# A mixture-of-experts block on eight cores: VectorE copies two weight pieces ahead of the multiplication instead of behind the first result tile

## The chip, the cores and the metric

One Trainium2 chip, 8 cores, one sequence of the batch on each core. A core has TensorE (PE), VectorE (DVE), ScalarE (ACT), GpSimd (POOL) and SyncE (SP), which run their own instruction streams and meet at semaphores. The metric is the device time of the slowest core in microseconds, the median of several executions.

## The reference, cut to what matters

A decoder block: two mixers share an input and an output projection, then each token goes to two of 32 SwiGLU experts, then a final norm. The change lies in the expert part:

```python
gu = xblk @ w_gate_up[e]               # 128 tokens x 2048  @  2048 x 1024
g, u = jnp.split(gu, 2, axis=-1)
return (jax.nn.silu(g) * u) @ w_down[e]   # 128 x 512  @  512 x 2048
...
y = yb.reshape(n_pad, d) * buf_gate[:, None].astype(h.dtype)
out = jnp.zeros((t, d), h.dtype).at[buf_tok].add(y)
```

## The kernel before, in words

The first 1209 us of a core's time hold the modulation vectors, the mixers, the output projection and the routing. The last 150 us add the two results of each token and normalise. Between them the experts run.

The expert part goes through NU = 66 units of up to 128 rows of one expert. Units 0 to 5 use the first three experts, whose weights are kept in SBUF beforehand. The 60 units from NSU = 6 on are places: the place of a unit has an index list (`widx`), made on the chip from the router's counts, that says which expert's weights to fetch. 29 experts share the 60 places. A place of the same expert as the one before it has indices out of bounds and fetches nothing, so about half of the places move no weights; how often an expert has two, three or four places in a row depends on its count of tokens.

An expert's weights are six pieces of 128 x 4096 elements: 0 to 3 are gate and up, 4 and 5 are down. GpSimd fetches each by an indirect DMA that casts float32 to bfloat16 into a staging tile `kept[0][i]` (`pool_weights`, L1097). VectorE copies it from there into one of two homes, `kept[1]` or `kept[2]` in turn (`dve_copy`, L1190), because the staging tile must hold the expert for the place after, should that be a repeat. The next fetch into staging tile i waits for that copy (semaphore `copied[i]`), and the copy waits for the landing (`w_in_place[i]`) and for the home to be free (`ring_free`: TensorE has finished with the place two before).

One round r of the loops does, on each engine and in this order:

- GpSimd (`pool_moe`): fetches of pieces 0 and 1 of place r+1; the scatter of results of unit r-2 (L1103); one index table (L1074); the gather of the tokens of unit r+5 (L1085); fetches of 4 and 5 of place r; fetches of 2 and 3 of place r+1. All of them go through one software queue.
- TensorE (`pe_moe`): gate and up of unit r (L1253, 32 matmuls, 8 for each piece), the transposes of the next tokens (L1240), down of unit r-1 (L1275, 16 matmuls in four tiles, three PSUM banks), the transposes of unit r's activation (L1262). Down's fourth tile waits for VectorE's first result, and these last transposes wait for VectorE's multiplication.
- ScalarE: SiLU (L1178) and the copies out of the transposes.
- VectorE (`dve_moe`): copies of pieces 2 and 3 of place r; the multiplication silu(g) * u of unit r (L1212); the first of four result tiles of unit r-1 (L1200, read from PSUM and scaled); copies of 0 and 1 of place r+1; result tiles 1 to 3; copies of 4 and 5 of place r.

SyncE's loads for the last part of the kernel wait for the last copies of pieces 0 and 1 (L1146) and of 2 to 5 (L1154).

Of the kernel before, what the change touches and what calls it, by code (L numbers as in the profile page):

```python
# [28 lines left out]
NSU = 2 * NSE  # L29
NDU = NE - NSE + (2 * S - (NE - NSE)) // UT  # L30
NU = NSU + NDU
# [82 lines left out]
def build():  # L114
# [42 lines left out]
    with es:  # L157
# [891 lines left out]
        with contextlib.ExitStack():  # L1049
# [17 lines left out]
            def home_of(u, i):  # L1067

                if u < NSU:
                    return kept[u // 2][i]  # L1070
                return kept[1 + u % 2][i]
# [84 lines left out]
            def ring_free(eng, u, i):  # L1156

                if i < 4:
                    eng.wait_ge(gu_done, u - 1)
                else:  # L1160
                    eng.wait_ge(dn_done, 4 * (u - 1))
# [25 lines left out]
            def dve_copy(u, i):  # L1187
                dve.wait_ge(w_in_place[i], 16 * (u - NSU + 1))
                ring_free(dve, u, i)
                dve.tensor_copy(out=home_of(u, i)[:], in_=kept[0][i][:]).then_inc(copied[i], 1)  # L1190

            def dve_result(u, og):
                d = 4 * u + og
                cs = slice(og * 512, (og + 1) * 512)
                if u == 0 and og == 0:
                    dve.wait_ge(gate2_in, 16)
                if u >= NY and og == 0:
                    dve.wait_ge(y_out[u % NY], 16 * (u // NY))
                dve.wait_ge(dn_done, d + 1)
                dve.scalar_tensor_tensor(out=ysb[u % NY][:, cs], in0=ps[3 + d % 3][:], scalar=tkf[:, u, 2:3], in1=gate2[:, cs],  # L1200
                                         op0=ALU.mult, op1=ALU.mult).then_inc(y_done, 1)

            def dve_moe():
                for r in range(NU + 1):
                    if NSU <= r < NU:
                        for i in (2, 3):
                            dve_copy(r, i)
                    if r < NU:
                        dve.wait_ge(silu_done, r + 1)
                        if r >= 1:  # L1210
                            dve.wait_ge(at_done, r)
                        dve.tensor_tensor(out=av[:], in0=sg[:], in1=ps[1][:], op=ALU.mult).then_inc(act_done, 1)  # L1212
                    if r >= 1:
                        dve_result(r - 1, 0)
                    if NSU <= r + 1 < NU:
                        for i in (0, 1):
                            dve_copy(r + 1, i)
                    if r >= 1:
                        for og in (1, 2, 3):
                            dve_result(r - 1, og)  # L1220
                    if NSU <= r < NU:
                        for i in (4, 5):
                            dve_copy(r, i)
# [67 lines left out]
            pool_moe()  # L1291
            act_moe()
            dve_moe()
            pe_moe()

# [141 lines left out]
```

## Time and profile before

| what | value |
|---|---|
| median of 3 runs | 2675.4 us (2672.74 to 2677.59) |
| the profiled execution | 2661.81 us |
| its span on the slowest core, core 5 | 2660.2 us |
| spans of the other cores | 2597.3 to 2650.2 us |
| busy on core 5 | PE 1873.5, DVE 1288.2, POOL 759.9, ACT 435.2 us |
| chain that ended last, DMA's share | 46%, of it the fetches of gate and up 33% |
| VectorE's copies, L1190 | 360, 432.6 us busy, mean 1232 ns |

Times are counted from the start of the core's span. The DMA share of a window is the mean busy share of the core's 16 DMA engines in it; it can come out a little over 1. The idle time in brackets is that of the engine ahead of the instruction, with what ended it.

### The profile page before, as it was taken

The numbers are of one execution on the slowest core, as the hardware profiler recorded it, in microseconds if no ns is written. First come the engines' busy times: TensorE is split into PE (matmuls) and PEld (weight loads), VectorE is DVE, ScalarE is ACT, GpSimd is POOL, SyncE is SP. The second block draws the span as 40 slices with busy tenths as digits, with TensorE's granted clock in tenths as the row PEclk, the third lists the DMA queues.
The fourth block names the chain that finished last, engine by engine and source line by source line (L and its number), as shares of the span: only waits on it lengthen the run. The fifth ranks groups of instructions, "written<-read, shape, count | busy, mean of one in ns | idle before, by whom it ended". The sixth has DMA issues, their size and how long they took to land.

```text
span 2660.2 us, 27879 instructions; the slowest of 8 cores (2597.3 to 2660.2 us)
## 1 busy us (share of the span) xinstructions
PE 1873.5 (70%) x9672; PEld 844.4 (32%) x9672; DVE 1288.2 (48%) x1742; ACT 435.2 (16%) x568; POOL 759.9 (29%) x705
## 2 busy tenths in 40 slices
PE   0247999999999988178666766673567666676633
PEld 0123444444444444033333322231233222233210
DVE  0145535333336776614544545442345454455588
ACT  1143121000001322121111111110011111111122
POOL 0000000000000011234555545542255555544300
PEclk9668999999999999588787878887787788788865
DMA  9898676877785678969999797899999999999498
GB/s 186 159 250 140 120 133 123 149 138 128 141 138 182 201 178 176 152 110 163 169 181 180 142 187 145 147 174 181 166 173 173 177 174 179 177 173 173 146 323 325
DMA packets 118086, 454.39 MB, mean 171 GB/s; under 512 B 51880, under 2 KB 55336, under 8 KB 71360
## 3 DMA queue, kind: packets, MB, share of 16 engines
q0 software_dynamic: 92560, 348.68, 74.6%
q1 hardware_dynamic: 25392, 103.94, 12.6%
q8 instruction: 82, 1.34, 0.2%
q14 instruction: 52, 0.43, 0.1%
HBM read 1098.49 MB, written 77.71 MB: 442 GB/s over the span
## 4 chain that ended last, share of the span: by engine, by line
DMA 46%; PE 31%; DVE 10%; issue 6%; POOL 4%; ACT 1%; another core or an unknown queue 1%; SPq 0%; DVEq 0%; POOLq 0%; ACTq 0%
DMA w<-w_gate_up,widx 33%; PE ps L931 24%; DVE w L1190 4%; DMA wa<-w_ada 4%; DMA yy<-y_scr 3%; PE ps L1253 3%; POOL w L1097 3%; DMA xb<-x 2%; DMA yf<-x 1%; PE ps L1275 1%; PE ps L891 1%; DMA w<-w_down,widx 1%; DMA list_scr<-recs,place 1%; DVE tq L800 1%
## 5 line engine op out<-in xcount | busy, mean ns | idle before, releaser
L1253 PE MATMUL ps<-w,hgT 128*128 128x512 bf16 x2112 | 621.8, 456 | 426.0 <-DVE w L1190 423.7
L1190 DVE COPY w<-w 128x4096 bf16<-128x4096 bf16 x360 | 432.6, 1232 | 349.7 <-DMA w<-w_gate_up,widx 278.9
L1253 PEld LDWEIGHTS ps<-w,hgT 128*128 128x128 bf16 x2112 | 224.8, 111 | 784.6 <-issue 643.2
L1097 POOL DMA_INDIRECT w<-w_gate_up,widx x240 | 258.1, 1076 | 511.9 <-DVE w L1190 448.0
L931 PE MATMUL ps<-h,wc 128*128 128x512 bf16 x1536 | 339.5, 382 | 0.0
L1275 PE MATMUL ps<-w,aT 128*128 128x512 bf16 x1056 | 243.1, 384 | 6.1 <-DVE w L1190 6.1
L931 PE MATMUL ps<-wo,yT 128*128 128x512 bf16 x1024 | 231.0, 385 | 1.2 <-DVE yT L675 1.2
L1212 DVE TENSOR_TENSOR av<-sg,ps 128x512 bf16<-128x512 f32 x66 | 45.4, 688 | 349.6 <-ACT sg L1178 349.6
L931 PEld LDWEIGHTS ps<-h,wc 128*128 128x128 bf16 x1536 | 148.6, 98 | 188.7 <-issue 21.2
L1200 DVE SCALAR_TENSOR_TENSOR ysb<-ps,tk,gate 128x512 bf16<-128x512 f32 x264 | 186.5, 745 | 36.1 <-PE ps L1275 34.5
L1178 ACT ACTIVATE sg<-ps 128x512 f32<-128x512 f32 x66 | 39.4, 598 | 987.0 <-PE ps L1253 987.0
L397 POOL DMA_DIRECT2D wa<-w_ada x64 | 34.5, 540 | 575.2 <-PE ps L891 553.7
L1097 POOL DMA_INDIRECT w<-w_down,widx x120 | 146.3, 1219 | 58.0 <-issue 30.9
L1275 PEld LDWEIGHTS ps<-w,aT 128*128 128x128 bf16 x1056 | 102.5, 100 | 118.6 <-issue 12.2
L931 PEld LDWEIGHTS ps<-wo,yT 128*128 128x128 bf16 x1024 | 99.7, 99 | 119.7 <-issue 10.8
L1168 ACT ACTIVATE hgT<-psT 128x1024 bf16<-128x1024 bf16 x132 | 127.8, 1023 | 60.0 <-PE psT L1240 59.5
L1103 POOL DMA_INDIRECT y_scr<-ysb,tk x66 | 98.8, 1498 | 91.1 <-DVE ysb L1200 60.5
L1240 PE MATMUL psT<-identb,hgr 128*128 128x128 bf16 x1056 | 84.7, 244 | 55.6 <-DMA hgr<-h_scr,tk 55.6
L931 PE MATMUL ps<-wv,h 128*128 128x512 bf16 x512 | 119.4, 394 | 5.9 <-DVE h L570 5.9
L891 PE MATMUL ps<-wa,cb 128*32 128x512 bf16 x512 | 45.7, 438 | 108.7 <-DMA wa<-w_ada 108.7
L666 DVE TENSOR_TENSOR pre<-ps,cT 128x512 f32<-128x512 f32 x32 | 22.2, 692 | 202.4 <-PE ps L931 202.4
L931 PE MATMUL ps<-h,wv 128*128 128x512 bf16 x512 | 115.5, 379 | 0.0
(174 smaller groups left out, 1549.3 us busy)
## 6 DMA issues: line engine op xcount, KB each, us to landing
wa<-w_ada POOLq DMA_DIRECT2D x64, 1024.0 KB, 10.5
xb<-x SPq DMA_DIRECT2D x16, 1024.0 KB, 7.1
x_scr<-xb SPq DMA_DIRECT2D x16, 1024.0 KB, 14.1
x1t<-x_scr SPq DMA_DIRECT2D x16, 1024.0 KB, 24.9
yy<-y_scr SPq DMA_DIRECT2D x16, 1024.0 KB, 26.2
out<-ft POOLq DMA_DIRECT2D x16, 1024.0 KB, 11.1
wc<-w_c POOLq DMA_DIRECT2D x8, 1536.0 KB, 11.5
w<-w_gate_up POOLq DMA_DIRECT2D x12, 1024.0 KB, 20.1
```

The costliest lines, as they stand in the source:

```text
L891: m = pe.matmul(ps[5][32 * g:32 * g + 32, :], lhsT=cb[:, 2 * (n % NAP) + kk, :], rhs=wa[slot][:, kk, g * 512:(g + 1) * 512], start=(n % NA ...
L931: m = pe.matmul(b[:], lhsT=lhsT, rhs=rhs, start=(k == 0), stop=(k == len(pairs) - 1))
L1097: pool.indirect_dma_start(out=kept[0][i][:, :], out_offset=None, in_=rows, in_offset=bass.IndirectOffsetOnAxis(ap=widx[:, u - NSU, i:i + 1 ...
L1103: pool.indirect_dma_start(out=y_d, out_offset=bass.IndirectOffsetOnAxis(ap=tk[:, u, 1:2], axis=0), in_=ysb[u % NY][:, :], in_offset=None, ...
L1168: act.activation(out=hgT[u % 2][:, 8 * hf:8 * hf + 8, :], in_=psT[:, hf * HALF:(hf + 1) * HALF].rearrange("p (k t) -> p k t", t=128), func ...
L1178: act.activation(out=sg[:], in_=ps[0][:], func=AF.Silu).then_inc(silu_done, 1)
L1190: dve.tensor_copy(out=home_of(u, i)[:], in_=kept[0][i][:]).then_inc(copied[i], 1)
L1200: dve.scalar_tensor_tensor(out=ysb[u % NY][:, cs], in0=ps[3 + d % 3][:], scalar=tkf[:, u, 2:3], in1=gate2[:, cs], op0=ALU.mult, op1=ALU.mu ...
L1212: dve.tensor_tensor(out=av[:], in0=sg[:], in1=ps[1][:], op=ALU.mult).then_inc(act_done, 1)
L1240: m = pe.transpose(out=psT[:, k * 128:(k + 1) * 128], in_=hg[u % NHG][:, k * 128:(k + 1) * 128], identity=identb[:])
L1253: m = pe.matmul(ps[half][:], lhsT=hgT[u % 2][:, 4 * i + k, :], rhs=w[:, k, half * DE:(half + 1) * DE], start=(i == 0 and k == 0), stop=(i ...
L1275: m = pe.matmul(ps[3 + d % 3][:], lhsT=aT[:, k, :], rhs=w[k // 2][:, k % 2, og * 512:(og + 1) * 512], start=(k == 0), stop=(k == KE - 1))
```

## The change

In each round VectorE copies pieces 0 and 1 of the next place right behind the copies of 2 and 3, ahead of the multiplication; the four result tiles then follow the multiplication without a copy between them. Nothing else is edited; the instructions and their number are the same.

```diff
                     if NSU <= r < NU:
                         for i in (2, 3):
                             dve_copy(r, i)
+                    if NSU <= r + 1 < NU:
+                        for i in (0, 1):
+                            dve_copy(r + 1, i)
                     if r < NU:
                         dve.wait_ge(silu_done, r + 1)
                         if r >= 1:
                             dve.wait_ge(at_done, r)
                         dve.tensor_tensor(out=av[:], in0=sg[:], in1=ps[1][:], op=ALU.mult).then_inc(act_done, 1)
                     if r >= 1:
-                        dve_result(r - 1, 0)
-                    if NSU <= r + 1 < NU:
-                        for i in (0, 1):
-                            dve_copy(r + 1, i)
-                    if r >= 1:
-                        for og in (1, 2, 3):
+                        for og in range(4):
                             dve_result(r - 1, og)
```

## Rows read from the trace of the kernel before

**Rows 1.** Span and mean granted TensorE clock of the two longest cores

```profile
core 5: 2660.2 us, clock 0.845
core 6: 2650.2 us, clock 0.846
```

**Rows 2.** Windows, core 5: start:end, length, busy per engine, clock, DMA share, GB/s

```profile
1209.00:2504.00 1295.00, 866.86 (x4129) 389.51 (x4126) 630.05 (x664) 184.98 (x242) 637.17 (x528) 0.81 0.94 169
1254.00:1295.00 41.00, 30.74 (x152) 14.14 (x151) 20.84 (x22) 6.62 (x9) 21.81 (x19) 0.79 1.01 169
1790.00:1910.00 120.00, 46.14 (x204) 19.68 (x205) 33.28 (x34) 9.29 (x12) 26.87 (x27) 0.70 1.02 180
```

**Rows 3.** Windows, core 5, where the DMA engines stand idle

```profile
1490.00:1515.00 25.00, 19.71 (x96) 8.70 (x94) 16.85 (x19) 3.62 (x5) 15.01 (x12) 0.86 0.36 64
1594.00:1619.00 25.00, 19.04 (x93) 8.48 (x91) 17.36 (x19) 3.62 (x5) 16.57 (x13) 0.86 0.36 77
1660.00:1677.00 17.00, 13.65 (x66) 6.27 (x67) 9.64 (x11) 3.03 (x4) 7.73 (x7) 0.80 0.20 39
1915.00:1922.00 7.00, 6.59 (x34) 2.91 (x32) 6.57 (x8) 0.94 (x2) 3.02 (x3) 1.00 0.57 100
2335.00:2341.00 6.00, 6.00 (x32) 2.87 (x31) 5.70 (x7) 0.83 (x2) 2.23 (x2) 1.00 0.58 93
2455.00:2505.00 50.00, 37.36 (x190) 16.94 (x187) 32.70 (x37) 7.84 (x11) 25.26 (x18) 0.90 0.33 96
```

**Rows 4.** Timeline, core 5, two repeats in a row: start, length, engine, line

```profile
1660.84 3.50 DVE L1190 COPY w<-w 128x4096 bf16<-128x4096 bf16 x3 [4.01 <-DMA w<-w_down,widx]
...
1665.98 0.99 POOL L1097 DMA_INDIRECT w<-w_gate_up,widx  x1 [0.27 <-issue]
...
1670.61 0.69 DVE L1212 TENSOR_TENSOR av<-sg,ps 128x512 bf16<-128x512 f32 x1 [6.27 <-ACT sg L1178]
...
1672.21 2.35 DVE L1190 COPY w<-w 128x4096 bf16<-128x4096 bf16 x2
...
1674.20 1.23 POOL L1097 DMA_INDIRECT w<-w_gate_up,widx  x1 [7.23 <-DVE w L1190]
...
1676.46 4.66 DVE L1190 COPY w<-w 128x4096 bf16<-128x4096 bf16 x4
...
1677.34 1.62 POOL L1103 DMA_INDIRECT y_scr<-ysb,tk  x1 [0.65 <-issue]
...
1679.23 2.00 POOL L1074 DMA_INDIRECT tk<-list_scr,rowidx  x1 [0.27 <-issue]
```

**Rows 5.** Timeline, core 5, near the end of the places

```profile
2470.56 3.62 PE L1253 MATMUL ps<-w,hgT 128*128 128x512 bf16 x16
...
2476.60 5.30 PE L1253 MATMUL ps<-w,hgT 128*128 128x512 bf16 x16 [2.43 <-DVE w L1190]
```

**Rows 6.** Timeline, core 5, two places that fetch their weights, each after a repeat

```profile
1255.23 0.69 DVE L1212 TENSOR_TENSOR av<-sg,ps 128x512 bf16<-128x512 f32 x1 [5.24 <-ACT sg L1178]
...
1259.98 1.23 DVE L1190 COPY w<-w 128x4096 bf16<-128x4096 bf16 x1 [1.92 <-DMA w<-w_gate_up,widx]
...
1261.12 2.06 DVE L1200 SCALAR_TENSOR_TENSOR ysb<-ps,tk,gate 128x512 bf16<-128x512 f32 x3
...
1263.98 1.59 POOL L1103 DMA_INDIRECT y_scr<-ysb,tk  x1 [1.02 <-DVE ysb L1200]
...
1269.22 0.99 POOL L1097 DMA_INDIRECT w<-w_down,widx  x1 [0.27 <-issue]
...
1272.44 1.32 DVE L1190 COPY w<-w 128x4096 bf16<-128x4096 bf16 x1 [4.35 <-DMA w<-w_gate_up,widx]
...
1308.45 1.38 POOL L1097 DMA_INDIRECT w<-w_down,widx  x1 [0.27 <-issue]
...
1314.66 1.23 DVE L1190 COPY w<-w 128x4096 bf16<-128x4096 bf16 x1 [4.96 <-DMA w<-w_gate_up,widx]
```

**Rows 7.** Windows, core 6: a stretch in which its DMA engines stand idle

```profile
1592.00:1626.00 34.00, 26.65 (x136) 12.37 (x137) 23.01 (x25) 6.05 (x8) 21.53 (x16) 0.90 0.21 47
```

## The prediction, made before the changed kernel was built

> **What bounds the kernel now.** I read the cores first: core 5 is the longest, core 6 is 10.0 us shorter [rows 1], the other six lie lower still. So the time is core 5's, unless it gains over 10 us more than core 6. Then I cut its expert part into windows. From the first place to the last, 1209 to 2504 us, the DMA share is 0.94, while no compute engine is busy over 67% (TensorE 866.86 of 1295 us) [rows 2]. In a stretch where a place that fetches and a repeat alternate it is 1.01, and in one where every place fetches 1.02, at 169 and 180 GB/s [rows 2]. There the weights' transfers are the bound, and the order of VectorE's work can't shorten them; the 424 us that TensorE waits for copies in the page are mostly waits for landings passed on. What an edit of the order can win is the time in which the DMA engines stand idle. Looking for that gives six windows [rows 3]: three large ones, two small ones and the last 50 us.
>
> The timeline of the third window tells what they are. Counting six copies to a place, place 26 fetched, 27 and 28 are repeats of its expert, 29 fetches again. The last data of place 26 land at 1660.84, where the copy that waited for them starts [rows 4]. The next transfer with data is piece 0 of place 29. GpSimd issues it at 1674.20, after 7.23 us in which it waited for VectorE's copy of piece 0 of place 28 [rows 4], which by the old order stands behind the multiplication (1670.61) and the first result. So the idle DMA comes from a copy that has had its data for long, since a repeat moves none, and that stands in VectorE's queue behind a multiplication that waits for TensorE. With a single repeat between two fetches the same wait is there, but the queue of transfers still has work; with two repeats in a row it has run dry.
>
> **The change part by part.** *Two repeats in a row.* The copies of 27's pieces 2 and 3 end at 1660.84 + 3.50 = 1664.34 [rows 4]. The copies of 28's pieces 0 and 1 now follow at once, 7.9 us ahead of 1672.21, and end near 1666.7, still ahead of the multiplication at 1670.61, which they don't delay. GpSimd, however, has its own order: it is at 28's piece 3 at 1665.98 and could be at 29's piece 0 at 1665.98 + 0.99 + 0.27 = 1667.2 [rows 4]. That is 7.0 us ahead of 1674.20, and the lower of the two gains holds. Against it: its issues lie beside VectorE copies now. Beside copies an issue took 1.62 and 2.00 us, alone 0.99 [rows 4]; two of them cost up to 1.3 us more, which leaves 5.7. For it: results 1 to 3 come two copies (2.35 us) earlier, so the round's scatter and what GpSimd has behind it start earlier. I take 6.5 of the bounds 5.7 and 7.0.
> Is it given back at once? Pieces 0 and 1 take about 6 us each (a pair of places has one expert, six pieces, in the 41 us of the first stretch [rows 2], where 6 x 6 = 36 leaves some 4 to 5 for scatter and gather), then come scatter and gather. The fetch of 29's piece 2 is issued behind that scatter, behind results that wait for the multiplication of 27, which doesn't move. Without the copies between results it comes 1 to 2 us earlier; the transfers ahead of it end 6.5 us earlier. In the old order they last until about 1674.2 + 12 + 4 = 1690, with a microsecond or two for the start 1692. The fetch of piece 2 is the fifth issue behind 1679.23 + 2.00, so near 1685: a cover of 7 us, of which 6.5 less 1 to 2 are used up. The cover holds. Three such windows make 3 x 6.5 = 19.5 us.
>
> *The two small windows.* Idle 0.43 x 7 = 3.0 and 0.42 x 6 = 2.5 us [rows 3]; the transfer that ends each comes 5.7 us or more earlier, so both close: 5.5 us.
>
> *The end.* From 2455 to 2505 no weights are left to fetch (share 0.33 [rows 3]) and the rounds run at the pace of the engines. TensorE ends the first half of gate and up at 2470.56 + 3.62 = 2474.18 and starts the second at 2476.60, after 2.43 us for VectorE's copy of piece 2 [rows 5]; VectorE reached that copy behind the copies of the next place's 0 and 1. These 2.35 us now lie where it waits for SiLU: 2.35 us for each of two rounds, 4.7. The second half took 5.30 us after that wait, the first 3.62 [rows 5]; if it goes faster without the wait, up to 1.7 us more a round, together 8. I take 5.5, bounds 2.4 and 8. The loads for the last part wait for the same copies and move with them.
>
> *Places that fetch, behind a repeat: the price.* Here the moved copies wait. The multiplication of place 7 was at 1255.23; piece 1 of place 8 landed at 1259.98, so the copy ends at 1261.21 and the multiplication comes 6.0 us later [rows 6]. Queued behind it: TensorE's transposes of that activation, down's fourth tile (through the first result), all gate and up of place 8, the four results, the copies of 7's pieces 4 and 5; on GpSimd the scatter, and behind it table, gather and the fetches of 8's own 4 and 5. TensorE has two pieces waiting then instead of one: 16 matmuls are 3.62 us [rows 5], or twice that if the clock is granted at its lower level after the wait, which it has caught up with when piece 3 comes at 1272.44 [rows 6]. VectorE: multiplication 0.69, four results of 0.7, and about a microsecond in which the fourth waits for down's last tile: 1261.2 + 0.7 + 2.8 + 1 = 1265.7, where it was 1261.12 + 2.06 = 1263.2 [rows 6]. So the scatter slips 2.5 us, from 1263.98, and the fetch of piece 4 from 1269.22 to 1271.7 [rows 6]. Its turn comes when piece 3 has landed, at 1272.44 or somewhat later: the cover was 3.2 us here and is 0.7 then. At the next fetching place it was 1314.66 - 1308.45 = 6.2 us [rows 6] and would be 3.7. I cost this at zero, at most 1 us for each of 29 fetching places.
> In the stretch without repeats the copies of 0 and 1 wait likewise, but five pieces are queued there: zero. The first places: the multiplication slips about a microsecond under a full queue: zero.
>
> *Sum.* 19.5 + 5.5 + 5.5 = 30.5 us on core 5: span 2660.2 to 2629.7, profiled execution 2661.81 to about 2631. The median is 13.6 us above the profiled execution; I take the same difference off it: 2675.4 - 30.5 = 2644.9, say 2645. Core 6 has idle windows of the same kind (one of 34 us at a share of 0.21 [rows 7]) and should gain about as much; it would be the longest only if it gained less than 2650.2 - 2629.7 = 20.5. So core 5 stays the longest.
>
> A rule weighed against this: beside copies, GpSimd's issues take 1.62 and 2.00 us instead of 0.99 [rows 4]. The Trainium skill says why (SBUF — State Buffer, "Who interferes with whom"): a VectorE copy in a 2-port mode holds the port pair that it shares with GpSimd, whose descriptor generation is fully blocked meanwhile. The change makes runs of six copies where there were four, so this rule speaks against it. By the rows, GpSimd completes an issue between copies of a run; were it blocked for the whole run, it is the second rival below.
>
> **The rivals.** (1) *The landing takes the place of the wait.* VectorE held by piece 1 makes the fetch of pieces 4 and 5 late at every fetching place, and the full queue gets gaps. If the fetch slips by the whole 6.0 us and not by 2.5, a cover of 3.2 leaves a gap of 2.8; times 29 fetches that is 81 us, less the 30.5 won: 2726. It costs from a slip of 3.2 us on and decides the sign at 3.2 + 30.5 / 29 = 4.3 us. For it: four things stand behind the multiplication. Against it: the results were already late by the same landing, and two copies leave their path. Chance 0.09.
> (2) *GpSimd is shut out by the runs of copies.* Issues only after 1666.7, then two at 1.26: piece 0 of place 29 at 1669.2, a gain of 5.0 in place of 6.5, and in each fetching place up to 1 us lost where the cover is thin (say a third of 29): 30.5 - 4.5 - 10 = 16, so 2659. Chance 0.13. The rule on the port pair in the Trainium skill (SBUF — State Buffer, "Who interferes with whom") would, read strictly, give this time.
> (3) *The edit does nothing measurable*: the transfers of the next expert start earlier, but the fetch of its piece 2, which waits for results, opens the same gap behind piece 1; only the end's 4.7 us and a little stay: 2670 to 2676. Speaks for it: the cover of 7 against 6.5. Chance 0.10.
> (4) *More than forecast*: the large windows close wholly, 0.64 x 25 twice and 0.80 x 17 [rows 3], 45.6 + 5.5 + 8 = 59, 2616. Against it: GpSimd's order bounds the start. Chance 0.04.
>
> **How the numbers follow.** The forecast, 2630 to 2656, has 0.64. The range, 2628 to 2672, takes in the second rival and the near half of the third, and leaves out the first and the fourth. A measurement of this kernel can tell about 0.2%, 5.4 us, from no change. Faster by more: 0.64 + 0.13 + 0.04 = 0.81; slower by more: 0.09; between: 0.10.
>
> **What would show it.** Right: the DMA share in the windows after two repeats rises from 0.2 to 0.36 towards 0.6, and GpSimd's wait of 7.2 us for the copy ahead of piece 0 is gone; the multiplication ahead of a fetching place starts some 6 us after SiLU; TensorE's wait of 2.43 us near the end is gone; the share in the stretches at 1.01 stays. Wrong: a share under 0.97 in these stretches (rival 1), longer GpSimd issues (2), the idle window moved behind piece 1 of the new expert (3), or another core being the longest.

## The result: 2660.9 us, and the profile after

| | before | after |
|---|---|---|
| median, same chip, 22 executions each | 2676.1 us | 2660.9 us |
| ratio after / before, 95% interval | | 0.9949 [0.9935, 0.9964] |
| the profiled execution | 2661.8 us | 2683.1 us |
| core 5, span | 2660.2 us | 2645.6 us |
| core 6, span | 2650.2 us | 2664.2 us |

The changed kernel is 0.51% faster, 13.7 us by the ratio; 30.5 us were forecast. Direction and range hold, the size doesn't. The ratio leaves out two executions of the changed kernel in which the cores of one half of the chip ran longer at a lower clock; the medians above have them in, and differ by 15.2 us. The profiled execution of the changed kernel is slower than its median because cores 0 and 1 stood out in it (2663.2 and 2681.3 us): from 2000 to 2280 us both had a DMA share of 0.82 to 0.83 and a granted clock of 0.77 to 0.78, where core 5 had 1.00 and 0.84. So what follows reads core 5, the core of the prediction, and core 6 beside it. Rows answering to [rows 1], spans of the changed kernel:

```profile
core 1: 2681.3 us, clock 0.854
...
core 5: 2645.6 us, clock 0.861
core 6: 2664.2 us, clock 0.856
```

Windows of the changed kernel, core 5: start:end, length, busy of PE, PEld, DVE, ACT and POOL, clock, DMA share, GB/s. First the whole part with the places, which answers to the first of [rows 2]; then the idle part of the third window, two small windows, and the end, which answer to [rows 3]:

```profile
1213.00:2490.00 1277.00, 863.19 (x4114) 388.18 (x4112) 635.82 (x664) 185.30 (x242) 645.22 (x525) 0.84 0.96 171
...
1664.00:1671.50 7.50, 6.76 (x26) 2.76 (x27) 4.00 (x4) 0.21 (x1) 6.20 (x5) 0.57 0.08 8
...
1913.00:1920.00 7.00, 7.00 (x43) 3.45 (x41) 4.82 (x6) 2.54 (x3) 1.96 (x2) 1.00 1.03 175
2330.00:2336.00 6.00, 6.00 (x38) 3.72 (x37) 3.06 (x5) 2.54 (x3) 1.13 (x2) 0.78 1.05 213
...
2452.00:2502.00 50.00, 35.83 (x196) 16.83 (x194) 33.44 (x36) 7.25 (x10) 24.30 (x17) 0.98 0.48 137
```

The whole share rose from 0.94 to 0.96. The small windows are closed (1.03 and 1.05, where they were 0.57 and 0.58), the last 50 us move more (0.48, was 0.33). The window behind two repeats is open still: 7.5 us at 0.08. In the first stretch where fetches and repeats alternate the share fell a little: 0.99 and 173 GB/s over 1260 to 1490 us, where it was 1.01 and 178 over 1255 to 1485; further on, from 1925 to 2325 us, it is 1.00 in both.

**Where on the path the time went.** I cut core 5's expert part at the landings of piece 3 of six places; a landing is the start of the copy that waited for it, at its line L1190 in the timeline. Places 18 to 21, 21 to 26 and 26 to 29 hold the three large windows, 62 to the last copy is the end, 8 to 18 and 29 to 62 are the rest. "Of it small" is places 36 to 38 and 56 to 58, which hold the two small windows. The names that are not explained yet are those of the experiments below. Microseconds, one profiled execution each:

| kernel | 8-18 | 18-21 | 21-26 | 26-29 | 29-62 | of it small | 62-last copy | sum |
|---|---|---|---|---|---|---|---|---|
| before | 209.1 | 59.7 | 104.3 | 61.1 | 738.8 | 79.5 | 58.8 | 1231.8 |
| before_again | 209.5 | 59.6 | 100.8 | 64.1 | 729.4 | 82.0 | 59.1 | 1222.5 |
| after | 212.5 | 58.7 | 97.8 | 57.9 | 737.6 | 75.4 | 49.3 | 1213.8 |
| after_again | 210.5 | 56.2 | 100.1 | 58.3 | 731.2 | 76.8 | 54.5 | 1210.8 |
| after_third | 210.4 | 55.9 | 100.0 | 56.0 | 734.8 | 76.2 | 52.5 | 1209.5 |
| piece0_ahead | 208.0 | 57.0 | 102.8 | 57.9 | 723.9 | 74.2 | 53.2 | 1202.8 |
| after_pool_first | 208.0 | 55.9 | 99.8 | 57.4 | 729.8 | 81.9 | 53.4 | 1204.3 |
| after_late_scatter | 208.9 | 54.3 | 98.7 | 56.1 | 731.2 | 78.1 | 49.5 | 1198.7 |
| before_late_scatter | 211.4 | 57.6 | 103.2 | 59.4 | 742.6 | 83.5 | 60.3 | 1234.5 |
| piece0_late_scatter | 208.3 | 56.8 | 105.0 | 60.8 | 732.7 | 82.4 | 58.3 | 1221.7 |
| ahead_last4 | 208.9 | 59.2 | 101.5 | 64.8 | 738.2 | 83.2 | 54.0 | 1226.6 |
| ahead_not_last4 | 213.2 | 56.7 | 100.6 | 57.2 | 734.0 | 75.2 | 58.3 | 1220.0 |
| late_scatter_again | 207.6 | 49.9 | 96.9 | 53.8 | 738.0 | 76.3 | 51.2 | 1197.4 |
| late_pool_first | 207.8 | 56.6 | 99.3 | 57.6 | 734.3 | 77.1 | 50.8 | 1206.4 |

Before and after are of one chip; after_third, ahead_not_last4, late_scatter_again and late_pool_first of a third; the others of a second. The sum leaves out what lies ahead of place 8, which varies between executions of one kernel (1200 us to the landing at place 8: 72.4 and 62.1 before, 76.5, 91.0 and 70.0 after) and is no part of the change.

One pair of executions can't carry the smaller differences: the rest of the kernel before was 947.9 us in one and 938.9 in another. But up to place 61 ahead_last4 has the old order too, and ahead_not_last4 the new one. So there are three traces of the old order and four of the new, and their means give:

- the three large windows: 225.1 to 213.9 (old 224.6 to 225.5, new 211.9 to 214.6), so 11.2 us instead of 19.5; the first two pairs give 10.7 and 9.9;
- the small windows: 81.5 to 75.9 (79.5 to 83.2, and 75.2 to 76.8), so 5.6 us, forecast 5.5;
- the rest without the small windows: 863.1 to 870.1 (856.9 to 868.5, and 864.9 to 874.6), so the places that fetch cost about 7 us instead of nothing. The two sets overlap; the size is known to some 4 us;
- the end, where ahead_not_last4 counts as old and ahead_last4 as new: 58.8 to 52.5 (58.3 to 59.1, and 49.3 to 54.5), so 6.3 us, forecast 5.5.

**The third window after.** Timeline of the changed kernel, core 5 (start, length, engine, line, idle before and its releaser), answering to [rows 4]:

```profile
1662.23 5.77 DVE L1190 COPY w<-w 128x4096 bf16<-128x4096 bf16 x5 [5.64 <-DMA w<-w_down,widx]
1664.22 1.62 POOL L1097 DMA_INDIRECT w<-w_down,widx  x1 [2.94 <-DVE w L1190]
...
1666.11 2.00 POOL L1097 DMA_INDIRECT w<-w_gate_up,widx  x1 [0.27 <-issue]
...
1669.65 0.99 POOL L1097 DMA_INDIRECT w<-w_gate_up,widx  x1 [0.27 <-issue]
...
1672.06 0.69 DVE L1215 TENSOR_TENSOR av<-sg,ps 128x512 bf16<-128x512 f32 x1 [4.06 <-ACT sg L1178]
1673.91 2.78 DVE L1200 SCALAR_TENSOR_TENSOR ysb<-ps,tk,gate 128x512 bf16<-128x512 f32 x4 [1.16 <-PE ps L1273]
...
1677.48 1.59 POOL L1103 DMA_INDIRECT y_scr<-ysb,tk  x1 [5.58 <-DVE ysb L1200]
1679.34 2.00 POOL L1074 DMA_INDIRECT tk<-list_scr,rowidx  x1 [0.27 <-issue]
...
1686.02 1.38 POOL L1097 DMA_INDIRECT w<-w_gate_up,widx  x1 [0.27 <-issue]
1686.03 1.25 DVE L1190 COPY w<-w 128x4096 bf16<-128x4096 bf16 x1 [3.65 <-DMA w<-w_gate_up,widx]
...
1697.26 1.29 DVE L1190 COPY w<-w 128x4096 bf16<-128x4096 bf16 x1 [4.42 <-DMA w<-w_gate_up,widx]
...
1703.35 1.23 DVE L1190 COPY w<-w 128x4096 bf16<-128x4096 bf16 x1 [4.79 <-DMA w<-w_gate_up,widx]
```

The last data of place 26 land at 1662.23. GpSimd issues piece 0 of place 29 at 1669.65, 7.4 us later; it was 13.4 [rows 4]. The wait of 7.23 us for the copy is gone. But the scatter now waits 5.58 us for the results, and five issues later the fetch of piece 2 starts at 1686.02, just as piece 1 has landed (1686.03). The same three landings in the kernel before, with the issue of piece 2:

```profile
1685.28 0.99 POOL L1097 DMA_INDIRECT w<-w_gate_up,widx  x1 [0.27 <-issue]
...
1691.87 1.23 DVE L1190 COPY w<-w 128x4096 bf16<-128x4096 bf16 x1 [4.38 <-DMA w<-w_gate_up,widx]
...
1700.96 1.34 DVE L1190 COPY w<-w 128x4096 bf16<-128x4096 bf16 x1 [3.62 <-DMA w<-w_gate_up,widx]
...
1706.60 1.23 DVE L1190 COPY w<-w 128x4096 bf16<-128x4096 bf16 x1 [4.29 <-DMA w<-w_gate_up,widx]
```

Counted from the last landing of place 26, piece 1 came at 31.0 and now comes at 23.8 us (7.2 won), piece 2 at 40.1 and 35.0 (5.1 won), piece 3 at 45.8 and 41.1 (4.6 won). So the fill of the gap worked, and a third of it was given back one piece later. The other large windows agree. In the three of after and the three of after_again piece 2 was issued 2.9 us behind to 4.2 ahead of the landing of piece 1 and landed 8.4 to 13.3 us behind it; in before and before_again the lead was 5.7 to 6.9 us and piece 2 came 6.9 to 10.1 us behind piece 1.

**Where GpSimd waits now.** Groups of instructions from the landing at place 8 to the one at place 62 (busy, mean ns | idle before, by releaser), kernel before:

```profile
L1097 POOL DMA_INDIRECT w<-w_gate_up,widx x217 | 234.4, 1080 | 474.3 <-DVE w L1190 417.6 <-issue 56.1 <-DVE ysb L1200 0.5
...
L1097 POOL DMA_INDIRECT w<-w_down,widx x108 | 131.7, 1220 | 54.7 <-issue 27.6 <-DVE w L1190 27.1
...
L1103 POOL DMA_INDIRECT y_scr<-ysb,tk x54 | 80.2, 1486 | 40.7 <-issue 23.4 <-DVE ysb L1200 17.3
```

and the changed kernel, with TensorE's two groups:

```profile
L1251 PE MATMUL ps<-w,hgT 128*128 128x512 bf16 x1728 | 509.6, 458 | 276.3 <-DVE w L1190 276.0
...
L1097 POOL DMA_INDIRECT w<-w_gate_up,widx x217 | 248.3, 1144 | 281.9 <-DVE w L1190 223.4 <-issue 58.2 <-DVE ysb L1200 0.3
L1273 PE MATMUL ps<-w,aT 128*128 128x512 bf16 x864 | 216.2, 400 | 108.0 <-DVE ysb L1200 107.8
...
L1097 POOL DMA_INDIRECT w<-w_down,widx x109 | 138.7, 1273 | 66.1 <-DVE w L1190 35.3 <-issue 30.8
...
L1103 POOL DMA_INDIRECT y_scr<-ysb,tk x54 | 76.5, 1416 | 200.8 <-DVE ysb L1200 194.9 <-issue 5.9
```

GpSimd's wait for copies ahead of the fetches of gate and up fell by 194 us, and its wait for results ahead of the scatter rose by 178. Its waits for VectorE's copies and results together hardly changed: 417.6 + 27.1 + 17.3 = 462.0 us before, 223.4 + 35.3 + 194.9 = 453.6 after. Everything behind the scatter in its order, the fetches of 4, 5, 2 and 3 among it, starts hardly earlier than before. That is the reading which the experiments test.

### The profile page after: what moved, and what is told of

Read it like the earlier page. It is cut to its first block, busy times and chain, and to the rows that moved or that the text cites. A ratio compares the mean times of both kernels' runs of the same rounds, so it can differ in the third digit from the quotient of the medians.

```text
span 2681.3 us, 27879 instructions; the slowest of 8 cores (2606.0 to 2681.3 us)
## 1 busy us (share of the span) xinstructions
PE 1870.3 (70%) x9672; PEld 845.0 (32%) x9672; DVE 1289.7 (48%) x1742; ACT 440.6 (16%) x568; POOL 781.6 (29%) x705
## 4 chain that ended last, share of the span: by engine, by line
DMA 39%; PE 31%; issue 11%; DVE 10%; another core or an unknown queue 5%; POOL 3%; ACT 1%; DVEq 0%; SPq 0%; POOLq 0%; ACTq 0%
DMA w<-w_gate_up,widx 25%; PE ps L931 22%; DVE w L1190 5%; DMA yy<-y_scr 4%; DMA wa<-w_ada 4%; PE ps L1251 3%; POOL w L1097 2%; DMA xb<-x 2%; PE ps L1273 2%; DMA x_scr<-xb 2%; DMA yf<-x 1%; PE ps L891 1%; DVE ysb L1200 1%; DVE tq L800 1%
## 5 line engine op out<-in xcount | busy, mean ns | idle before, releaser
L1251 PE MATMUL ps<-w,hgT 128*128 128x512 bf16 x2112 | 595.3, 444 | 244.7 <-DVE w L1190 205.6
L1190 DVE COPY w<-w 128x4096 bf16<-128x4096 bf16 x360 | 427.1, 1227 | 425.1 <-DMA w<-w_gate_up,widx 313.0
L1273 PE MATMUL ps<-w,aT 128*128 128x512 bf16 x1056 | 269.1, 403 | 204.9 <-DVE ysb L1200 199.4
L1097 POOL DMA_INDIRECT w<-w_gate_up,widx x240 | 266.6, 1111 | 247.9 <-DVE w L1190 170.6
L1273 PEld LDWEIGHTS ps<-w,aT 128*128 128x128 bf16 x1056 | 100.8, 101 | 334.8 <-issue 244.9
L1103 POOL DMA_INDIRECT y_scr<-ysb,tk x66 | 92.7, 1405 | 356.2 <-DVE ysb L1200 343.4
L1097 POOL DMA_INDIRECT w<-w_down,widx x120 | 153.9, 1282 | 50.6 <-issue 34.0
L931 PEld LDWEIGHTS ps<-wo,yT 128*128 128x128 bf16 x1024 | 99.3, 99 | 121.0 <-issue 10.0
L891 PE MATMUL ps<-wa,cb 128*32 128x512 bf16 x512 | 45.8, 439 | 110.8 <-DMA wa<-w_ada 110.8
## 6 DMA issues: line engine op xcount, KB each, us to landing
x1t<-x_scr SPq DMA_DIRECT2D x16, 1024.0 KB, 27.1
```

The source lines that it names most:

```text
L891: m = pe.matmul(ps[5][32 * g:32 * g + 32, :], lhsT=cb[:, 2 * (n % NAP) + kk, :], rhs=wa[slot][:, kk, g * 512:(g + 1) * 512], start=(n % NA ...
L931: m = pe.matmul(b[:], lhsT=lhsT, rhs=rhs, start=(k == 0), stop=(k == len(pairs) - 1))
L1097: pool.indirect_dma_start(out=kept[0][i][:, :], out_offset=None, in_=rows, in_offset=bass.IndirectOffsetOnAxis(ap=widx[:, u - NSU, i:i + 1 ...
L1103: pool.indirect_dma_start(out=y_d, out_offset=bass.IndirectOffsetOnAxis(ap=tk[:, u, 1:2], axis=0), in_=ysb[u % NY][:, :], in_offset=None, ...
L1251: m = pe.matmul(ps[half][:], lhsT=hgT[u % 2][:, 4 * i + k, :], rhs=w[:, k, half * DE:(half + 1) * DE], start=(i == 0 and k == 0), stop=(i ...
L1273: m = pe.matmul(ps[3 + d % 3][:], lhsT=aT[:, k, :], rhs=w[k // 2][:, k % 2, og * 512:(og + 1) * 512], start=(k == 0), stop=(k == KE - 1))
```

## The experiments

The theory after the result: the change removed GpSimd's wait for a copy, and the wait for results ahead of the scatter took its place; the places that fetch pay for piece 1 being copied ahead of the multiplication; the end is a gain of its own. Rivals: the price comes from slower GpSimd issues beside longer runs of copies, or there is no price and the windows simply gave less. All ratios are to the kernel before on the same chip.

**The two kernels again**, on the second chip, with no edit.

> The kernel before, timed for its cores one by one. Theory A (the prediction's: core 5 sets the time of the kernel before): core 5 is the longest in most executions, near 2660 us of span, core 6 about 10 us shorter. Theory B (the one profiled execution misled: in it core 6 started its expert part 10 us earlier than in the execution of the changed kernel): core 6 is the longest or equal to core 5 in half of the executions or more, near 2660 to 2665, and then the time of the changed kernel (core 6 at 2664 in its profile) is core 6's gain, not core 5's. Ratio 1.000.

Measured: 1.0036 [0.9999, 1.0073].

> The changed kernel again, with a profile of its own, beside the others on one chip. Ratio 0.993 to 0.997. Core 5 near 2646 us of span, core 6 near 2657 and the longest. In the profile, core 5: the three windows behind two repeats keep 10 to 13 us idle each instead of 15 to 16, the last 50 us lose about 9.

Measured: 0.9953 [0.9905, 1.0002]. The result repeats. The kernel before against itself came out 0.36% off, so a difference of 0.3% between two runs says little unless a row of the trace stands behind it. The interval of the second touches 1, so by itself it doesn't show a gain; it agrees with the first, and after_third below does too. The spans also correct the prediction's first view. Medians by core on this chip: core 5 2642, core 6 2641 us before (2640 and 2649 in the ten executions of before_again); 2625 and 2626 after. The lead of 10.0 us that core 5 had [rows 1] belonged to one execution.

**Only piece 0 ahead.** Piece 1 is copied behind the first result, as before.

```diff
                     if NSU <= r + 1 < NU:
-                        for i in (0, 1):
-                            dve_copy(r + 1, i)
+                        dve_copy(r + 1, 0)
...
                     if r >= 1:
-                        for og in range(4):
+                        dve_result(r - 1, 0)
+                    if NSU <= r + 1 < NU:
+                        dve_copy(r + 1, 1)
+                    if r >= 1:
+                        for og in (1, 2, 3):
                             dve_result(r - 1, og)
```

> Half of the change: only piece 0 is copied ahead of the multiplication; piece 1 stays behind the first result tile. Theory C (VectorE held by the landing of piece 1 costs what the idle windows win, rival 1 in small): faster than the changed kernel by 5 to 10 us, ratio 0.990 to 0.992, since piece 0 alone opens the next fetch as early, and the multiplication slips little. Theory D (the fetch of the third piece, behind results, table and gather on GpSimd, bounds the window): about the changed kernel's time, ratio 0.994 to 0.997, because with piece 0 early the same fetch of piece 2 comes as late; it may lose the part of the gain that piece 1 had at the end.

Measured: 0.9926 [0.9884, 0.9967], not apart from the whole change. The table splits it: the three windows sum to 217.7 us (before_again 224.6, after_again 214.6), the small ones to 74.2, and the rest without these to 857.8, at the low end of the old order's three (856.9 to 868.5) and under all four of the new order. The other kernel with piece 0 alone, piece0_late_scatter, has 858.6 there. So piece 0 alone brings most of the windows and no price is seen; by these two traces the price hangs on piece 1. At a place that fetches its landing holds the multiplication, as the first rival had it, only at a tenth of the rival's size.

**The fetches of the round ahead of scatter, table and gather**, on top of the change:

```diff
+                    if r >= NSU:
+                        for i in (4, 5):
+                            pool_weights(r, i)
+                    if NSU <= r + 1 < NU:
+                        for i in (2, 3):
+                            pool_weights(r + 1, i)
                     if r >= 2:
                         pool_out(r - 2)
...
-                    if r >= NSU:
-                        for i in (4, 5):
-                            pool_weights(r, i)
-                    if NSU <= r + 1 < NU:
-                        for i in (2, 3):
-                            pool_weights(r + 1, i)
```

> The changed kernel, and on GpSimd the scatter of results, the index table and the gather of tokens of a round issued behind the fetches of the round instead of ahead of them. Theory D: the fetch of piece 2 behind two repeats no longer waits for results and for three issues of 1.6 to 2.0 us; the idle windows of core 5 shrink by 3 to 6 us each, and the time falls by 10 to 20 us against the changed kernel, ratio 0.987 to 0.991. Theory C: fetches of 4 and 5 at fetching places come 4 us earlier too, so a gain as well, but spread over all places: the share in the alternating stretches rises and the gain is 15 us or more. Theory E (the cores share a memory rate, idle time won is given back as longer transfers): the idle time falls by 10 to 20 us and the time by less than half of that, ratio 0.992 to 0.996.

Measured: 0.9912 [0.9875, 0.9950]. Behind a repeat, the fetch of piece 4 is now issued 5.0 us ahead of the landing of piece 3 (median of core 5's 25 such places); in after and after_again it is 3.5 and 3.2, in before and before_again 6.0 and 5.8, with piece 0 alone 6.1. The rest without the small windows is 856.0 us, under all four of the new order, so no price is seen in this one execution. The windows are another matter, and there theory D was wrong. Piece 2 is issued 6.8 to 7.1 us ahead of the landing of piece 1 in all three and follows it by 7.0 to 7.5 us, so the lead works as the trace of the kernel before had it. Yet the three sum to 213.1 us, as in the changed kernel, and the small windows to 81.9, as before the change. GpSimd's waits for VectorE are not shorter either (211.6 + 253.9 = 465.5 us for copies over 1250 to 2410 us). The edit has only moved the issues: scatter, table and gather of the round now stand ahead of the next expert's piece 0, behind fetches that wait for copies. In the third window, where the last data of place 26 land at 1640.68, piece 0 is issued 11.3 us later, where it was 7.4:

```profile
1648.11 1.01 POOL L1103 DMA_INDIRECT y_scr<-ysb,tk  x1 [0.27 <-issue]
...
1651.95 0.99 POOL L1097 DMA_INDIRECT w<-w_gate_up,widx  x1 [0.27 <-issue]
```

**The scatter one round later.** `pool_out(r - 3)` has its results long before GpSimd comes to it; four result buffers allow it.

```diff
-                    if r >= 2:
-                        pool_out(r - 2)
+                    if r >= 3:
+                        pool_out(r - 3)
...
-                for u in (NU - 2, NU - 1):
+                for u in (NU - 3, NU - 2, NU - 1):
                     pool_out(u)
```

It ran on the changed kernel, on the kernel before, and on the kernel with piece 0 alone.

> The changed kernel, with GpSimd's scatter of results one round later (unit r-3 in round r), so that no fetch stands behind results that wait for the multiplication. Theory D (the wait for VectorE's copy was replaced on GpSimd by the wait for the results ahead of the scatter): behind repeats, GpSimd reaches the next expert's piece 0 and piece 2 up to 5 us earlier; the three idle windows of core 5, 12 us each in the changed kernel, go to 8 or less; the fetch of piece 4 at fetching places regains its cover of 6 us, from 3 to 3.5, and the period of two places falls from 41.6 to 41.0 us. Together 20 to 25 us faster than the changed kernel on cores 5 and 6, ratio 0.984 to 0.988. Theory F (the engines' own pace bounds the windows, and the landing of piece 1 the fetching places): windows stay at 12, cover at 3.5, gain under 5 us, ratio 0.992 to 0.995.

Measured: 0.9872 [0.9850, 0.9894].

> The same move of the scatter in the kernel before. There the fetch of pieces 0 and 1 waits for VectorE's copies behind the multiplication, which comes later than the results of the unit before, so the scatter is rarely what GpSimd waits for: theory D expects the windows at 15 to 16 us as before and at most 5 us won, ratio 0.998 to 1.000. If it gives 10 us or more, results were in the way of fetches before the change already, and the change did not create that wait.

Measured: 1.0028 [0.9998, 1.0058].

> Only piece 0 copied ahead of the multiplication, and the later scatter. If the late multiplication of the changed kernel (behind the landing of piece 1) costs something that the later scatter does not take away, this is the fastest, 3 to 6 us faster than the changed kernel with the later scatter, ratio 0.982 to 0.986. If the cost was only through the scatter, both are equal within 2 us, or this one is slower by the 1 to 3 us that piece 1 wins at the end.

Measured: 0.9948 [0.9916, 0.9980]. This is the clearest of the tests. On the kernel before the edit is worth nothing; on the changed kernel it adds 0.8 points to the 0.5 that the change has (0.35 points on the third chip, below). GpSimd's groups in after_late_scatter, from the landing at place 8 to that at 62:

```profile
L1097 POOL DMA_INDIRECT w<-w_gate_up,widx x216 | 240.8, 1115 | 340.7 <-DVE w L1190 282.5 <-issue 58.2
...
L1097 POOL DMA_INDIRECT w<-w_down,widx x108 | 152.2, 1409 | 190.9 <-DVE w L1190 172.0 <-issue 18.9
...
L1103 POOL DMA_INDIRECT y_scr<-ysb,tk x54 | 54.5, 1009 | 14.6 <-issue 14.0 <-DVE ysb L1200 0.3 <-PE psT L1238 0.3
```

The 194.9 us of waiting for results are gone, but GpSimd doesn't wait less. It now waits 282.5 + 172.0 = 454.5 us for copies, where copies and results together were 453.6. The wait has moved behind scatter, table and gather, most of it to the fetches of 4 and 5, which wait for VectorE's copies of the place before (172.0 us, was 35.3). The gain is that these three issues are done while GpSimd would have waited. The scatter's issue is shorter too (1009 ns, was 1416); in the window below it no longer falls beside a run of copies. The third window in its timeline:

```profile
1636.95 5.77 DVE L1190 COPY w<-w 128x4096 bf16<-128x4096 bf16 x5 [5.27 <-DMA w<-w_down,widx]
...
1644.37 0.99 POOL L1097 DMA_INDIRECT w<-w_gate_up,widx  x1 [0.27 <-issue]
...
1646.89 1.01 POOL L1103 DMA_INDIRECT y_scr<-ysb,tk  x1 [0.27 <-issue]
...
1659.83 1.61 POOL L1097 DMA_INDIRECT w<-w_gate_up,widx  x1 [0.27 <-issue]
...
1670.23 1.23 DVE L1190 COPY w<-w 128x4096 bf16<-128x4096 bf16 x1 [1.54 <-DMA w<-w_gate_up,widx]
...
1676.79 3.50 DVE L1190 COPY w<-w 128x4096 bf16<-128x4096 bf16 x3 [5.33 <-DMA w<-w_gate_up,widx]
```

Piece 0 is issued 7.4 us behind the last landing, as in the changed kernel, and piece 2 at 22.9 (was 23.8); pieces 2 and 3 land at 33.3 and 39.8 us, another 1.7 and 1.3 earlier. The gain of the piece 2 issue is small here; in late_scatter_again it comes 19.3 us behind the last landing in the mean of the three windows, and these sum to 200.6 us. Piece 0 alone doesn't profit. Its groups over 1250 to 2410 us, first without the late scatter, then with it:

```profile
L1103 POOL DMA_INDIRECT y_scr<-ysb,tk x54 | 78.2, 1448 | 55.5 <-DVE ysb L1200 42.7 <-issue 12.9
```

```profile
L1097 POOL DMA_INDIRECT w<-w_gate_up,widx x216 | 232.3, 1076 | 416.5 <-DVE ysb L1200 234.1 <-DVE w L1190 127.0 <-issue 55.4
...
L1103 POOL DMA_INDIRECT y_scr<-ysb,tk x54 | 118.2, 2190 | 14.6 <-issue 14.3 <-DVE ysb L1200 0.3
```

With piece 0 alone only 42.7 us of waiting for results stood ahead of the scatter, since the fetch of the next piece 1 waits for its copy behind the first result. (The program has this fetch wait for the copy alone; the profile names the result just ahead of it.) So there was little to move away. And the issue of the scatter grew from 1448 to 2190 ns, as it now falls beside a run of copies. In the third window it lasts as long as the whole run:

```profile
1653.83 5.76 DVE L1190 COPY w<-w 128x4096 bf16<-128x4096 bf16 x5
...
1653.96 6.51 POOL L1103 DMA_INDIRECT y_scr<-ysb,tk  x1 [0.27 <-issue]
```

The large and the small windows are then nearly as long as before the change (222.5 and 82.4 us). That I expected piece 0 with the late scatter to do as well as the whole change with it was wrong for these reasons.

**The new order in the last four rounds alone**, and, on the third chip, in all but these:

```diff
+                    ahead = r >= NU - 4
...
-                    if NSU <= r + 1 < NU:
+                    if ahead and NSU <= r + 1 < NU:
                         for i in (0, 1):
                             dve_copy(r + 1, i)
```

with the old place of the copies under `not ahead`; the second kernel has `r < NU - 4`.

> The change in the last rounds alone (62 to 66); all others as before. The prediction's term for the end is 5.5 us (bounds 2.4 and 8); the profiles of core 5 show 59 us before and 49 to 54 us after from the last data to the last copy, so 5 to 9.5. Theory A: cores 5 and 6 gain 5 to 8 us, ratio 0.997 to 0.998, and the rest of the change's gain, some 8 to 10 us, is all that windows less price leave. If it gains as much as the whole change (15 to 17 us), windows and price cancel out.

Measured: 0.9971 [0.9947, 0.9994].

> The new order in all rounds but the last four, the complement of the run with the last four rounds alone (0.9971). If the gain is a sum of separate terms (windows less the price at the places that fetch, and the end), this is what is left: 0.995 - 0.997 + 1 = 0.998, some 5 to 8 us faster than before. If the end were all of the gain, and the windows only paid for the price, it comes out at 1.000; if the end is only faster because the places ahead of it are, it comes out near 0.995.

Measured: 0.9969 [0.9941, 0.9998]. The two add up: 0.29% and 0.31% make 0.60%, where the whole change has 0.51%, 0.47% and (below) 0.85%; each of the two is known to about 0.25 points. So about half of the gain is the end. In the table the end is 54.0 us with the last four rounds alone and 58.3 with all others, before 58.8 and 59.1. All eight cores say the same: from the multiplication of unit 62 to that of 65 the mean over the cores is 49.8 and 50.3 us in before and before_again, 50.2 in ahead_not_last4, 44.2 in ahead_last4, 45.5 and 43.9 in after and after_again. So the end's gain comes from its own rounds. The windows' gain less the price is the other half.

**Is there more?** On the third chip the changed kernel, the late scatter again, and the late scatter with the fetches ahead.

> The changed kernel once more, as a yardstick for the three beside it: 0.995 of the kernel before, as measured so far.

Measured: 0.9915 [0.9881, 0.9949].

> The changed kernel with the scatter one round later, again. If its 0.9872 is real, 0.985 to 0.990, and below the changed kernel beside it by 15 to 20 us; if it was the luck of one set of executions (the start of the expert part lies up to 50 us apart between them), 0.995.

Measured: 0.9880 [0.9847, 0.9914]; core 5 2630 and core 6 2637 us (medians), 10 and 16 below the changed kernel beside it.

> The scatter one round later and, on top, GpSimd's fetches of pieces 4, 5, 2 and 3 ahead of scatter, table and gather. Theory: both edits take the same wait for the results out of the way of the fetches, so the second adds nothing to the first: 0.985 to 0.990, DMA idle in the windows behind two repeats as with the late scatter alone. Rival: they take away different things (one the wait for results, the other 5 us of issues ahead of the fetches), and add up: 0.983 or less.

Measured: 0.9902 [0.9866, 0.9938]. The late scatter holds, though against the changed kernel beside it the intervals overlap here; on the second chip they don't. The order of the fetches adds nothing to it. That both take the same wait away is only part of the reason: in late_pool_first, as in after_pool_first, piece 0 is issued 11.3 us behind the last landing (mean of the three windows), with the late scatter alone 7.4 to 7.7. The best kernel found is the change with the late scatter: 0.9872 and 0.9880, some 32 to 34 us less than before.

## Why the forecast was right in direction and not in size

**The bound, and that idle DMA is what can be won**: right. The gain sits where the share was low, and in the stretches at 1.01 nothing was won.

**Three windows, 19.5 us**: the mechanism is right, the term mis-sized; 11.2 us. The start of the transfers came 5.9 us earlier (13.4 to 7.4), between the bounds 5.7 and 7.0. (The lower bound should have been 5.4: issues of 1.62 and 2.00 us in place of two of 0.99 cost 1.6 us, not 1.3.) What failed is the step "the cover holds". The cover is how far ahead of the landing of piece 1 the fetch of piece 2 is issued. The forecast put it at 7 us in the old order, of which 6.5 less 1 to 2 would be used up, so 1.5 to 2.5 would be left. In the old order it was 6.6: piece 2 was issued 24.4 us behind the last landing, forecast 24.2 (1685 less 1660.84, though it is the fourth issue behind the table and not the fifth). In the new order nothing was left. Piece 1 landed 7.2 us earlier, not 6.5, and the fetch of piece 2 came only 0.6 us earlier (23.8), not 1 to 2. And a fetch that is issued in the microsecond in which the one ahead of it lands isn't in time. Piece 2 landed 11.2 us after its issue and after piece 1; with 6.6 us of lead, in the kernel before, it landed 9.1 after piece 1; with the queue full, piece 3 follows in 6.1. So 2.1 of the 7.2 us were lost there, the third rival in part, and 1.4 more in place 26 just ahead of the window, which is dearer now (its last piece came 15.3 us behind its piece 3, now 16.7). The results "1 to 2 us earlier" came true: the multiplication of place 27 starts 9.8 us behind the last landing in both kernels [rows 4], and the scatter is issued 5.4 us later, where it was 6.7. But the issues behind the scatter took longer, the gather's 1.62 us instead of 1.00, which is why the fetch won half of that only. Of the 2.35 us of copies taken out between the results, 1.16 went into the first result's wait for TensorE's down.

**Small windows, 5.5 us**: right; 5.6 us in the means of three and four traces, and their shares say closed.

**The end, 5.5 us**: about right; 6.3 us in the mean, inside 2.4 to 8 in all executions of the new order but one (9.5). TensorE's rows there, which answer to [rows 5]:

```profile
2455.17 3.61 PE L1251 MATMUL ps<-w,hgT 128*128 128x512 bf16 x16 [1.52 <-DVE w L1190]
...
2467.55 3.61 PE L1251 MATMUL ps<-w,hgT 128*128 128x512 bf16 x16 [0.74 <-DVE w L1190]
...
2481.21 3.61 PE L1251 MATMUL ps<-w,hgT 128*128 128x512 bf16 x16 [2.02 <-DVE w L1190]
```

In the kernel before the three last rounds waited 2.43, 2.43 and 2.38 us there, now 1.52, 0.74 and 2.02, and the halves behind the waits took 5.20, 5.30 and 3.61 us, now 3.61 each. So the two together give 6.2 us over three rounds, 3.0 of it from the waits and 3.3 from the faster halves. The wait is shortened, not gone. The granted clock over the last 50 us is 0.98, where it was 0.90 [rows 3].

**The price, at zero**: wrong; about 7 us, 0.2 to 0.3 us for each of 29 fetches, which is inside the "at most 1 us" that was stated and not summed. Its steps were right but for the last, that no price follows while the cover stays above zero. Place 8 after the change:

```profile
1264.59 0.68 DVE L1215 TENSOR_TENSOR av<-sg,ps 128x512 bf16<-128x512 f32 x1
...
1268.75 1.59 POOL L1103 DMA_INDIRECT y_scr<-ysb,tk  x1 [2.34 <-DVE ysb L1200]
...
1273.88 0.99 POOL L1097 DMA_INDIRECT w<-w_down,widx  x1 [0.27 <-issue]
...
1276.50 3.50 DVE L1190 COPY w<-w 128x4096 bf16<-128x4096 bf16 x3 [3.77 <-DMA w<-w_gate_up,widx]
```

The multiplication waits for piece 1; the cover of piece 4 is 2.6 us here, where it was 3.2 and 0.7 was forecast. Over all such places its median fell from 6.0 and 5.8 to 3.5 and 3.2 us, a slip of 2.5, as forecast. What was wrong is to take every positive cover for enough. By the windows an issue wants some 5 us of lead, an estimate from one landing (11.2 less the 6.1 of a transfer). The traces lean that way and don't settle it. The rest without the small windows is 864.9 to 874.6 us in the four kernels with a cover of 3.2 to 3.5. In the four edits of the changed order with a cover of 5.0 or more (after_pool_first, late_pool_first and the two with the late scatter) it is 856.0, 865.0, 862.1 and 869.3, lower in the mean by 7.0 but overlapping. And before_late_scatter has 870.4 with a cover of 6.0.

**"Core 5 stays the longest"**: wrong, and it was read from one execution. Core 6 sets the time in 17 of 20 executions of the changed kernel. On the second chip it won 14 us and core 5 17, on the third 17 and 26 (medians). One reason shows in its window with three repeats, which answers to [rows 7]:

```profile
1606.00:1640.00 34.00, 27.75 (x144) 13.14 (x148) 24.50 (x25) 6.05 (x8) 23.26 (x17) 0.90 0.22 49
```

The share is 0.22, as it was 0.21. My reading, not tried: there GpSimd reaches the next expert only after a further round, and the rounds run at the pace of TensorE and VectorE, which the change leaves as it was.

**The rivals.** (1) The mechanism is there, a slip of 2.5 us, below its turning point of 4.3, and costs some 7 us instead of 81. (2) Its 2659 us is all but the time measured, but by another road: it has 5.0 us won at the start of piece 0, where 5.9 came. Issues beside the run of five copies took 1.62 and 2.00 us in the third window, so one more is slowed than in a run of three; the fetches of gate and up became 64 ns longer on average, 14 us over 217, most of them with time to spare. GpSimd wasn't shut out in the changed kernel: no issue took over 2.5 us on any core between 1250 and 2500 us. At another run of five copies in the changed kernel's timeline three issues in a row are slow:

```profile
1504.95 5.78 DVE L1190 COPY w<-w 128x4096 bf16<-128x4096 bf16 x5 [3.47 <-DMA w<-w_down,widx]
1505.19 2.25 POOL L1097 DMA_INDIRECT w<-w_down,widx  x1 [0.27 <-issue]
...
1507.70 2.00 POOL L1097 DMA_INDIRECT w<-w_down,widx  x1 [0.27 <-issue]
...
1509.97 1.61 POOL L1097 DMA_INDIRECT w<-w_gate_up,widx  x1 [0.27 <-issue]
```

They take 2.25, 2.00 and 1.61 us where one alone takes 0.99, but two of them end inside the run, which lasts to 1510.73. The Trainium skill (SBUF — State Buffer, "Who interferes with whom") says that a copy in a 2-port mode fully blocks GpSimd for the whole instruction; the trace of the changed kernel agrees with a block of one copy's length, since issues end between the copies of a run. It isn't always so: in piece0_late_scatter the scatter's issue of 6.51 us, shown above, spans a run of five. (3) happened for a third of the window. (4) did not come: the windows stayed open. The sum for core 5, 11.2 for the windows, 5.6 for the small ones, 6.3 for the end, less 7.0, is 16.1 us, beside 13.7 by the ratio of the medians.

## What to carry to other kernels

When a wait is taken out of an in-order queue, look for the next wait in the same queue and price what stands behind it. Here GpSimd waited for VectorE 454 to 466 us in all, in the kernel before, the changed one and the two with GpSimd's order edited on top; what an edit of the order decides is which issues are done before the wait and which stand behind it. Moving the scatter one round later, worth nothing on its own, gave 0.8 and 0.35 points on top; moving it behind the fetches put it ahead of the next expert's first piece, and left the windows as they were. A transfer that is to keep a queue full needs a lead of several microseconds, not just a positive one. Where a change makes the lead smaller at many places, multiply even a small price by their number. Read which core is the longest from several executions before building a forecast on one core.

## What the runs showed of the hardware

- An indirect DMA that GpSimd shows as 1.38 us long had its data 11.2 us after its start, with the weights ahead of it landed (1686.02 to 1697.26), and the next landed 6.1 us later. The Trainium skill (Perfetto Trace Analysis, "DMA Instruction — SWDGE (GPSIMD)") says that the recorded end is that of descriptor generation and not of the data; the trace agrees.
- An indirect DMA's issue that GpSimd starts 0.12 to 0.16 us behind the start of a run of VectorE copies can last to the end of the run: 6.51 us beside five copies (piece0_late_scatter), 5.34 and 5.33 us beside four (before_late_scatter, at 1742.51 and 1899.47). Others beside such a run took 1.6 to 2.3 us, as in the rows of 1504.95 above.
- Near the end of the kernel before two halves of gate and up, each behind a wait of 2.43 us, took 5.20 and 5.30 us at a granted clock of 0.69 and 0.68, between the two levels of 1.2 and 2.4 GHz, so each ran in part at the lower. A third behind a wait of 2.38 us took 3.61 at 1.00, as did all three of the changed kernel behind waits of 0.74 to 2.02 us.
- The expert part of one and the same kernel began up to 21 us later on core 5 from one profiled execution to another (landing of piece 3 of place 8 at 1276.5, 1291.0 and 1270.0 us in after, after_again and after_third), which moves single profiles by more than the change did.
